# Up in three arms, one shared down: the instruction stream of TensorE in the expert loop of a hybrid decoder layer

## The chip, the cores and the metric

The kernel runs on one core of a Trainium2 chip. The time is device microseconds (us) of one execution; runs of one kernel mostly agree within 0.3%. A profile is one further execution, recorded by the hardware profiler. PE is TensorE (PEld its weight loads, PEldq what its sequencer does alone: branches, register work, waits), DVE VectorE, ACT ScalarE, POOL GpSimd, SP SyncE, which issues most DMAs.

## The reference

One decoder layer over 16 meta tokens and 1024 tokens, width 1024, float32: a diagonal state-space mixer and a sliding-window attention side by side, merged and added; then a mixture of 32 experts, of which each token takes four; then a norm. The stage that is changed is the experts:

```python
logits = (h @ router_w + router_b)
top_vals, top_idx = lax.top_k(logits, 4)
gates = softmax(top_vals)
# for each expert e, for the rows routed to it:
up = x @ w_up[e] + b_up[e]                       # 1024 -> 2048
act = clamped_swiglu(up[:, :1024], up[:, 1024:])
y = (act @ w_down[e] + b_down[e]) * gate         # 1024 -> 1024
# summed over each token's four rows, added to h, and normed
```

How many rows an expert gets depends on the data; 4096 (token, expert) pairs fall on 32 experts, 128 each in the mean.

## The kernel before

The mixers, their merge and the router run first. Then a loop of passes, one pass for each expert: the first 31 in a hardware loop (`pe.Fori(0, E_N - 1)`, L1272), the last unrolled behind it. A pass holds up to 192 rows, 128 as a first part and up to 64 as a rest. Each engine has its own program and its own loop; they meet at semaphores.

In a pass PE does `up` (L1224): 16 columns of 128 of the 2048 outputs, 8 blocks of the contraction each, so 128 float32 products with the weights as the stationary operand and the turned rows `x_T` as the moving one, of 128, 160 or 192 columns. The page counts 256 matmuls and 256 weight loads for these 128 products, as a float32 product is two of each. DVE and ACT drain, clamp and gate the result and split it into a high and a low part (`act_hl`, and `w_hi`, `lo_arena` for the weights of down). Then PE does `down` in four quarters (DN_CH): for the first 128 rows three products for each of two blocks and two halves of the output (L1246 to L1248, into banks 4 and 5), for the rest rows two products (L1253, L1254, into banks 6 and 7). Between the first and the second quarter PE turns the rows of the next pass (`turn_x`, L1204 and L1208). SP fetches the weights of later passes whenever a buffer comes free, POOL gathers and scatters rows.

Which of three codes a pass takes is decided on PE by the number of rows n, read at the pass's head:

```python
with pe.If(n < P + 1):          # L1260: 128 rows, no rest products
    up(p, P); down(p, False, ahead)
with pe.If(n > P):              # L1263
    with pe.If(n < P + 33):     # L1264: 160 rows
        up(p, P + 32); down(p, True, ahead)
    with pe.If(n > P + 32):     # L1267: 192 rows
        up(p, PASS); down(p, True, ahead)
```

Each arm is written out in full, one behind the other in PE's program, and holds its own down. A 128-row pass runs the first arm and jumps (L1263) to the loop's end; a 160-row pass jumps at L1260 over the first arm, and at its own end (L1267) over the third; L1272 closes the loop. The order of the work on PE is the order in which the code is written.

Of the kernel before, what the change touches and what calls it, by code (L numbers as in the profile page):

```python
# [20 lines left out]

# [2 lines left out]

# [3 lines left out]
P = 128  # L29
# [12 lines left out]
KT = D // P  # L42
# [12 lines left out]
E_N = 32  # L55
# [10 lines left out]
PASS = 192  # L66
# [66 lines left out]
def build_trunk(nc, x, meta_tokens, mix_norm_g, w_in, ssm_a_re, ssm_a_im, ssm_log_dt, ssm_b_re, ssm_b_im,  # L133
# [52 lines left out]
    with ExitStack() as ctx:  # L186
# [6 lines left out]
        bank = [ctx.enter_context(nc.psum_tensor(f"bank{i}", [P, 512], F32)) for i in range(8)]  # L193
# [371 lines left out]
        def sb(name, shape, dt=F32):  # L565
            return ctx.enter_context(nc.sbuf_tensor(name, shape, dt))[:]
# [4 lines left out]
        act_hl = sb("act_hl", [P, KT, 2 * PASS], F32R)  # L571
# [4 lines left out]
        w_hi = [sb(f"w_hi{b}", [P, 2, D], F32R) for b in range(DN_CH)]  # L576
# [16 lines left out]
        def up_chunk(c):  # L593
            n = c % RING
            return raw_up[c // RING][:, n * CHW:(n + 1) * CHW].rearrange("p (k f) -> p k f", f=512)

        def down_chunk(d, low=False):
            return (lo_arena if low else raw_down)[:, d * CHW:(d + 1) * CHW].rearrange("p (k f) -> p k f", f=D)
# [100 lines left out]
        def landed(engine, p, c):  # L699

            before_it = sum(len(chunks[m]) for m in range(NPRE) if slot_of[m] == c)
            engine.wait_ge(w_landed[c], p * 16 + 16 * (before_it + 1))
# [424 lines left out]
        def experts_pe(pe):  # L1127
# [4 lines left out]
            for s in range(NTOK + 4):  # L1132
                if s < NTOK:
                    t = s
                    for c in range(4):
                        if t == 0:
                            n = chunk_of[("out", c)]
# [4 lines left out]
                        for k in range(KT):  # L1142
                            ins = pe.matmul(bank[2 * (t % 2) + c // 2][:, (c % 2) * CH:(c % 2 + 1) * CH], m_T[:, k, t * P:(t + 1) * P], w[:, k, :],  # L1143
                                            start=(k == 0), stop=(k == KT - 1))
                        if c % 2:
                            ins.then_inc(h_ready, 1)
                if 1 <= s <= NTOK:
# [6 lines left out]
                    for c in range(2):  # L1154
                        for a in range(4):
                            ins = pe.transpose(bank[4 + c][:, a * P:(a + 1) * P], hf_rows[t % 2][:, (4 * c + a) * P:(4 * c + a + 1) * P], ident)
                        ins.then_inc(hf_turned, 1)
                if 2 <= s < NTOK + 2:
# [6 lines left out]
                    for k in range(KT):  # L1165
                        ins = pe.matmul(bank[6][:, 0:E_N], hf_T[t % 2][:, k, :], rout_w[:, k, :], start=(k == 0), stop=(k == KT - 1))
# [22 lines left out]
            for a in range(4):  # L1189
                ins = pe.transpose(bank[0][:, a * P:(a + 1) * P], raw_bias[:, a, :], ident)  # L1190
# [5 lines left out]
            def turn_x(p):  # L1196

                pe.wait_ge(gathered, p * 32 + 32)
                for b in range(4):
                    if not (isinstance(p, int) and p == 0):  # L1200
                        pe.wait_ge(up_drained, p * 8 + b - 3)
                    for a in range(2):
                        k = slice((2 * b + a) * P, (2 * b + a + 1) * P)
                        pe.transpose(bank[b][:, a * PASS:a * PASS + P], gat[0][:, k], ident)  # L1204
                for b in range(4):
                    for a in range(2):
                        k = slice((2 * b + a) * P, (2 * b + a + 1) * P)
                        ins = pe.transpose(bank[b][:, a * PASS + P:(a + 1) * PASS], gat[1][:, k], ident[0:PB, 0:PB])  # L1208
                    ins.then_inc(x_turned, 1)

            def up(p, rows):

                for u in range(UNITS):
                    m = u // 2
                    if u == 0:
                        pe.wait_ge(x_stored, p * 4 + 4)
                    if u >= 4:
                        pe.wait_ge(up_drained, p * UNITS + u - 3)
                    for a in range(2):
                        f = (u % 2) * CH + a * P  # L1220
                        for k in range(KT):
                            if u % 2 == 0 and a == 0 and k % 4 == 0:
                                landed(pe, p, 2 * m + k // 4)
                            ins = pe.matmul(bank[u % 4][:, a * PASS:a * PASS + rows], up_chunk(2 * m + k // 4)[:, k % 4, f:f + P],  # L1224
                                            x_T[:, k, 0:rows], start=(k == 0), stop=(k == KT - 1))
                            if u % 2 and a and k == 3:
                                ins.then_inc(pe_done, 1)
                    ins.then_inc(pe_done, 1)

            def down(p, rest, ahead):  # L1230

                for d in range(DN_CH):
                    if d == 1 and ahead:
                        turn_x(p + 1)
                    pe.wait_ge(lo_done, p * 4 + d + 1)
                    if d == 0:
                        pe.wait_ge(y_done, p + 1)
                    pe.wait_ge(a_done, p * 8 + 2 * d + 2 + 4)
                    low = down_chunk(d, low=True)
                    for kk in range(2):  # L1240
                        k = 2 * d + kk
                        first, last = k == 0, k == KT - 1
                        for c in range(2):
                            cs = slice(c * 512, (c + 1) * 512)
                            o = bank[4 + c][:, :]
                            pe.matmul(o, act_hl[:, k, 0:P], w_hi[d][:, kk, cs], start=first, stop=False)  # L1246
                            pe.matmul(o, act_hl[:, k, 2 * P:3 * P], w_hi[d][:, kk, cs], start=False, stop=False)  # L1247
                            ins = pe.matmul(o, act_hl[:, k, 0:P], low[:, kk, cs], start=False, stop=last)  # L1248
                        if rest:
                            for c in range(2):  # L1250
                                cs = slice(c * 512, (c + 1) * 512)
                                o = bank[6 + c][:, :]
                                pe.matmul(o, act_hl[:, k, P:2 * P], w_hi[d][:, kk, cs], start=first, stop=False)  # L1253
                                ins = pe.matmul(o, act_hl[:, k, P:2 * P], low[:, kk, cs], start=False, stop=last)  # L1254
                    ins.then_inc(pe_done, 1)

            def pe_pass(p, ahead):

                n = pe.value_load(over_row[0:1, bass.ds(p * 4 + 3, 1) if not isinstance(p, int) else slice(4 * p + 3, 4 * p + 4)], min_val=0, max_val=SEQ)
                with pe.If(n < P + 1):  # L1260
                    up(p, P)
                    down(p, False, ahead)
                with pe.If(n > P):  # L1263
                    with pe.If(n < P + 33):  # L1264
                        up(p, P + 32)
                        down(p, True, ahead)
                    with pe.If(n > P + 32):  # L1267
                        up(p, PASS)
                        down(p, True, ahead)

            turn_x(0)
            with pe.Fori(0, E_N - 1) as p:  # L1272
                pe_pass(p, True)
            pe_pass(E_N - 1, False)
            n = pe.value_load(over_row[0:1, 2:3], min_val=0, max_val=NOVER)
            with pe.If(n > 0):
                with pe.Fori(0, NOVER) as q:
                    with pe.If(q < n):
                        turn_x(q + E_N)
                        up(q + E_N, PASS)  # L1280
                        down(q + E_N, True, False)

        block = ctx.enter_context(nc.Block())

# [404 lines left out]
        def _(pe):  # L1689
# [201 lines left out]
            for c in range(4):  # L1891
                for kind, (name, rhs, c0) in enumerate(((("glu", c), gy_T, 0), (("glu", c), gy_T, 0),
# [3 lines left out]
                    for g in range(4):  # L1896
# [6 lines left out]
                        for k in range(kt):  # L1903
                            ins = pe.matmul(bank[u % 8][:, :], w[:, k, f:f + P], rhs[:, k, c0 + (g % 2) * 512:c0 + (g % 2 + 1) * 512],  # L1904
                                            start=(k == 0), stop=(k == kt - 1))
                        ins.then_inc(mix_ready, 1)
            experts_pe(pe)

# [25 lines left out]
```

## Time and profile before

| | |
|---|---|
| median of 3 runs | 3124.72 us (3118.41 to 3133.17) |
| profiled execution | 3124.85 us, its span 3123.0 us |
| PE busy | 2806.8 us, 90% of the span, 15843 matmuls |
| PEld busy | 2278.3 us, 73% |
| DVE, ACT, POOL busy | 40%, 24%, 13% |
| mean granted PE clock | 0.935 |
| DMA | 529.49 MB, mean 170 GB/s |
| first up product to the last pass's end | about 1375 to 3036 us |

Busy is the time an engine works on data; branches and waits are not in it. "Idle before" is an engine's idle time ahead of a group of instructions, and the name behind the arrow is what ended it; "issue" there means that the engine waited for nothing the profile shows. A row of instructions that stand on a source line has their count and the shortest, the median and the longest duration. The queue named "instruction" carries the engines' own programs.

### The profile page before, as it was taken

The page shows a single profiled execution, that of the slowest core. Times are in us where ns is not written, and L with a number is a line of the kernel's source. Part 1 is how long each engine was busy: PE and PEld are TensorE (multiplying, and loading weights), DVE is VectorE, ACT ScalarE, POOL GpSimd, SP SyncE. Part 2 cuts the span into 40 slices and gives each one's busy share as a digit, 9 for nine tenths or more (in the row PEclk, how much of TensorE's full clock was granted, in tenths as well). Part 3 has the DMA queues.
Part 4 walks back from the last instruction along what each step waited for, and adds up shares of the span by engine and source line. Part 5 has one row for each costly group of instructions (what it writes and reads, how often), then busy time and mean ns, then how long its engine had stood idle before and what let it go on. Part 6 is the DMA issues. An engine that isn't in the chain of part 4 may idle for free.

```text
span 3123.0 us, 42624 instructions
## 1 busy us (share of the span) xinstructions
PE 2806.8 (90%) x15843; PEld 2278.3 (73%) x15844; DVE 1254.1 (40%) x2614; ACT 756.2 (24%) x1227; POOL 408.1 (13%) x463
## 2 busy tenths in 40 slices
PE   6988879999999999968998998998989989999880
PEld 4666557777544448758898898998888989989770
DVE  3133322333211113344463564654445546646336
ACT  2110032332200002212232232332222323323221
POOL 1546310000000000220111010110100110110000
PEclk9999988999999999869999999999999999999995
DMA  5201100000011122356796797886768878978527
GB/s 156 63 25 30 41 14 14 13 0 13 17 38 41 41 82 76 122 190 230 266 330 220 248 335 269 305 293 212 270 237 284 278 266 310 332 249 300 185 83 303
DMA packets 248315, 529.49 MB, mean 170 GB/s; under 512 B 29586, under 2 KB 61842, under 8 KB 248147
## 3 DMA queue, kind: packets, MB, share of 16 engines
q1 hardware_dynamic: 207888, 462.01, 41.9%
q0 software_dynamic: 21504, 55.37, 5.4%
q10 hardware_dynamic: 18754, 9.52, 1.3%
q8 instruction: 148, 2.42, 0.3%
q14 instruction: 21, 0.16, 0.0%
HBM read 492.60 MB, written 42.63 MB: 171 GB/s over the span
## 4 chain that ended last, share of the span: by engine, by line
PE 86%; issue 5%; DVE 3%; DMA 2%; ACT 1%; ACTq 1%; POOL 1%; SPq 0%; POOLq 0%; DVEq 0%
PE bank L1224 33%; PE bank L1904 11%; PE bank L1858 4%; PE bank L1246 4%; PE bank L1247 4%; PE bank L1248 4%; PE bank L1143 4%; PE bank L1763 3%; PE bank L1847 3%; PE bank L1727 2%; PE bank L1781 2%; PE bank L1880 2%; PE bank L1254 2%; PE bank L1253 2%; PE bank L1882 1%
## 5 line engine op out<-in xcount | busy, mean ns | idle before, releaser
L1224 PE MATMUL bank<-arena,ring 128*128 128x128 f32 (+2 forms) x4096 | 545.0, 298 | 104.1 <-issue 104.1
L1224 PEld LDWEIGHTS bank<-arena,ring 128*128 128x128 f32 x4096 | 541.5, 201 | 111.2 <-issue 109.7
L1224 PE MATMUL bank<-arena 128*128 128x128 f32 (+2 forms) x4096 | 512.7, 287 | 0.0
L1224 PEld LDWEIGHTS bank<-arena 128*128 128x128 f32 x4096 | 509.7, 191 | 0.0
L1029 DVE TENSOR_SCALAR arena<-bank,arena 128x192 f32<-128x192 f32 x512 | 189.4, 411 | 484.8 <-PE bank L1224 483.8
L1904 PE MATMUL bank<-arena,ring 128*128 128x512 f32 x768 | 331.7, 595 | 0.8 <-issue 0.8
L1015 DVE TENSOR_TENSOR lo_arena<-arena,w_hi 128x2048 fp32r<-128x2048 f32 x128 | 292.0, 2281 | 0.0
L1904 PEld LDWEIGHTS bank<-arena,ring 128*128 128x128 f32 x768 | 146.6, 191 | 185.5 <-issue 185.5
L861 ACT ACTIVATE w_hi<-arena 128x2048 fp32r<-128x2048 f32 x128 | 242.6, 1895 | 0.0
L806 POOL DMA_INDIRECT y_rows_dram<-arena x64 | 62.4, 976 | 1264.5 <-ACT arena L893 1143.8
L1246 PE MATMUL bank<-w_hi,act_hl 128*128 128x512 f32 x512 | 206.8, 404 | 0.0
L1247 PE MATMUL bank<-w_hi,act_hl 128*128 128x512 f32 x512 | 200.7, 392 | 0.0
L1248 PE MATMUL bank<-lo_arena,act_hl 128*128 128x512 f32 x512 | 199.7, 390 | 0.0
L871 ACT ACTIVATE act_hl<-arena 128x384 fp32r<-128x384 f32 x128 | 67.0, 523 | 417.0 <-DVE arena L1044 417.0
L464 DVE COPY arena<-bank 128x256 f32<-128x256 f32 x128 | 54.3, 424 | 260.4 <-PE bank L1869 260.4
L867 ACT ACTIVATE arena<-arena 128x384 f32<-128x384 f32 x128 | 67.2, 525 | 364.5 <-DVE arena L1029 364.4
L1078 DVE TENSOR_TENSOR arena<-bank,arena 64x512 f32<-64x512 f32 x64 | 41.0, 678 | 276.7 <-ACT arena L888 276.7
L1858 PE MATMUL bank<-arena,ring 128*128 128x512 f32 x256 | 146.0, 670 | 0.0
L888 ACT ACTIVATE arena<-bank 64x512 f32<-64x512 f32 x64 | 34.6, 590 | 405.8 <-PE bank L1254 234.7
L394 ACT ACTIVATE arena<-arena 128x272 f32<-128x272 f32 x128 | 66.7, 521 | 262.4 <-DVE arena L466 262.4
L1763 PE MATMUL bank<-arena,ring 128*128 128x512 f32 x256 | 126.3, 633 | 0.0
L1143 PE MATMUL bank<-ring,arena 128*128 128x256 f32 x512 | 116.4, 390 | 1.6 <-DVE arena L507 1.6
(331 smaller groups left out, 3460.2 us busy)
## 6 DMA issues: line engine op xcount, KB each, us to landing
ring<-in_w_up_dram SPq DMA_DIRECT2D x128, 1024.0 KB, 6.9
arena<-in_w_up_dram SPq DMA_DIRECT2D x128, 1024.0 KB, 6.7
arena<-in_w_down_dram SPq DMA_DIRECT2D x128, 1024.0 KB, 6.1
arena<-y_rows_dram SPq DMA_DIRECT2D x8, 2048.0 KB, 17.1
ring<-in_w_in_dram SPq DMA_DIRECT2D x15, 1024.0 KB, 5.5
arena<-in_x_dram SPq DMA_DIRECT2D x16, 512.0 KB, 9.1
ring<-in_w_ssm_glu_dram SPq DMA_DIRECT2D x8, 512.0 KB, 4.1
ring<-in_w_attn_o_dram SPq DMA_DIRECT2D x4, 1024.0 KB, 5.7
```

Source lines behind the costliest of these rows:

```text
L861: act.activation(w_hi[d], down_chunk(d), ACT.Copy).then_inc(hi_done, 1)
L1015: dve.tensor_tensor(down_chunk(d, low=True), down_chunk(d), w_hi[d], ALU.subtract).then_inc(lo_done, 1)
L1029: ins = dve.tensor_scalar(dst[:, a, :], src[:, a, :], bias_now[j][:, f:f + 1], LIMIT, ALU.add, ALU.min)
L1143: ins = pe.matmul(bank[2 * (t % 2) + c // 2][:, (c % 2) * CH:(c % 2 + 1) * CH], m_T[:, k, t * P:(t + 1) * P], w[:, k, :], start=(k == 0), ...
L1224: ins = pe.matmul(bank[u % 4][:, a * PASS:a * PASS + rows], up_chunk(2 * m + k // 4)[:, k % 4, f:f + P], x_T[:, k, 0:rows], start=(k == 0) ...
L1246: pe.matmul(o, act_hl[:, k, 0:P], w_hi[d][:, kk, cs], start=first, stop=False)
L1247: pe.matmul(o, act_hl[:, k, 2 * P:3 * P], w_hi[d][:, kk, cs], start=False, stop=False)
L1248: ins = pe.matmul(o, act_hl[:, k, 0:P], low[:, kk, cs], start=False, stop=last)
L1763: ins = pe.matmul(pre_bank(NKV + n)[:, :], slot(("q", ft // 2))[:, k, (ft % 2) * P:(ft % 2 + 1) * P], hn_T[:, k, META + h * 512:META + (h ...
L1847: pe.matmul(bank[i % 2][:, 0:2 * P], q, k[0:HD + 1, bass.ds((it * 2 + half) * P + META, 2 * P)], start=True, stop=True)
L1858: ins = pe.matmul(bank[6 + n % 2][:, :], slot(("gs", 0))[:, k, (n // 2) * P:(n // 2 + 1) * P], hn_T[:, k, META + (n % 2) * 512:META + (n % ...
L1904: ins = pe.matmul(bank[u % 8][:, :], w[:, k, f:f + P], rhs[:, k, c0 + (g % 2) * 512:c0 + (g % 2 + 1) * 512], start=(k == 0), stop=(k == kt ...
```

## The change

PE's three arms now hold `up` alone, in the order 192, 160, 128 rows, and one `down` follows them for all sizes. In each quarter of that down the rest products stand ahead of the main ones, under a branch on n (L1240). The loop and the unrolled last pass both have this form; the code ahead of the loop and the programs of all other engines are as they were.

```diff
-            def down(p, rest, ahead):
+            def down(p, n, ahead):
 
                 for d in range(DN_CH):
                     if d == 1 and ahead:
                         turn_x(p + 1)
                     ...
                     low = down_chunk(d, low=True)
+                    with (pe.If(n > P) if n is not None else nullcontext()):
+                        for kk in range(2):
+                            k = 2 * d + kk
+                            for c in range(2):
+                                cs = slice(c * 512, (c + 1) * 512)
+                                o = bank[6 + c][:, :]
+                                pe.matmul(o, act_hl[:, k, P:2 * P], w_hi[d][:, kk, cs], start=(k == 0), stop=False)
+                                pe.matmul(o, act_hl[:, k, P:2 * P], low[:, kk, cs], start=False, stop=(k == KT - 1))
                     for kk in range(2):
                         ...
-                        if rest:
-                            for c in range(2):
-                                cs = slice(c * 512, (c + 1) * 512)
-                                o = bank[6 + c][:, :]
-                                pe.matmul(o, act_hl[:, k, P:2 * P], w_hi[d][:, kk, cs], start=first, stop=False)
-                                ins = pe.matmul(o, act_hl[:, k, P:2 * P], low[:, kk, cs], start=False, stop=last)
                     ins.then_inc(pe_done, 1)
 
             def pe_pass(p, ahead):
 
                 n = pe.value_load(...)
-                with pe.If(n < P + 1):
-                    up(p, P)
-                    down(p, False, ahead)
+                with pe.If(n > P + 32):
+                    up(p, PASS)
                 with pe.If(n > P):
                     with pe.If(n < P + 33):
                         up(p, P + 32)
-                        down(p, True, ahead)
-                    with pe.If(n > P + 32):
-                        up(p, PASS)
-                        down(p, True, ahead)
+                with pe.If(n < P + 1):
+                    up(p, P)
+                down(p, n, ahead)
```

In PE's program, between the first and the second arm, there stood (before) the end of the 128-row arm's down and the head of the 160-row arm:

```order
L1248 MATMUL bank<-lo_arena,act_hl 128x512
L1260 UNCONDITIONAL_BRANCH
L1263 COMPARE_AND_BRANCH
L1264 COMPARE_AND_BRANCH
L1216 REGISTER_ALU
L702 ISA
L1224 MATMUL bank<-arena,ring 128x160 x36
```

There now stands the end of the 192-row arm's up and the head of the 160-row arm:

```order
L1224 MATMUL bank<-arena 128x192 x16
L1262 UNCONDITIONAL_BRANCH
L1264 COMPARE_AND_BRANCH
L1265 COMPARE_AND_BRANCH
L1216 REGISTER_ALU
L702 ISA
L1224 MATMUL bank<-arena,ring 128x160 x36
```

The down that stood there has moved behind the third arm, where PE's program now goes from the 128-row up into it (L702 and L1218 set registers, L1235 to L1238 wait for the split activations and weights):

```order
L1224 MATMUL bank<-arena 128x128 x16
L1267 UNCONDITIONAL_BRANCH
L1235 REGISTER_ALU
L1237 REGISTER_ALU
L1238 ISA
L1240 COMPARE_AND_BRANCH
L1246 MATMUL bank<-w_hi,act_hl 128x512
L1247 MATMUL bank<-lo_arena,act_hl 128x512
```

L1246 and L1247 are the rest products there, and L1254 to L1256 the main ones. An unconditional branch that leads to the next instruction has no counterpart in the trace.

At the loop's end there stood on PE the rest products of the 192-row arm:

```order
L1254 MATMUL bank<-lo_arena,act_hl 128x512
L1267 UNCONDITIONAL_BRANCH
L1272 REGISTER_ALU
L1272 COMPARE_AND_BRANCH
L1259 TENSOR_LOAD arena
```

There now stands the last main product of the shared down; L1272 closes the loop as before, and what follows it is the unrolled pass:

```order
L1255 MATMUL bank<-w_hi,act_hl 128x512
L1256 MATMUL bank<-lo_arena,act_hl 128x512
L1272 REGISTER_ALU
L1272 COMPARE_AND_BRANCH
L1261 TENSOR_LOAD arena
```

The whole of the loop body lies between `TENSOR_LOAD` of n at its head and L1272, and is shorter by two downs.

## Rows read from the trace of the kernel before

**Rows 1.** Groups of PE by line and shape: busy, mean ns, idle before.

```profile
L1224 PE MATMUL bank<-arena,ring 128*128 128x128 f32 x2304 | 278.5, 286 | 58.7 <-issue 58.7
...
L1224 PE MATMUL bank<-arena,ring 128*128 128x160 f32 x1536 | 221.8, 308 | 32.9 <-issue 32.9
...
L1224 PE MATMUL bank<-arena,ring 128*128 128x192 f32 x256 | 44.7, 340 | 12.5 <-issue 12.5
```

**Rows 2.** Timeline of PE at eight places: start, us, line, count, idle before.

```profile
1369.49 1.94 PE L1204 MATMUL bank<-consts,arena 128*128 128x128 f32 x8 [21.53 <-DMA arena<-hf_dram,arena]
...
1374.94 20.17 PE L1224 MATMUL bank<-arena,ring 128*128 128x160 f32 x128 [2.46 <-issue]
...
1503.81 17.40 PE L1224 MATMUL bank<-arena,ring 128*128 128x128 f32 x128 [6.00 <-issue]
...
1589.36 14.45 PE L1224 MATMUL bank<-arena,ring 128*128 128x128 f32 x128
...
1665.32 0.50 PE L1246 MATMUL bank<-w_hi,act_hl 128*128 128x512 f32 x1
...
1685.41 0.40 PE L1254 MATMUL bank<-lo_arena,act_hl 128*128 128x512 f32 x1
...
1696.37 19.89 PE L1224 MATMUL bank<-arena,ring 128*128 128x160 f32 x128 [10.56 <-issue]
...
2424.32 16.30 PE L1224 MATMUL bank<-arena,ring 128*128 128x128 f32 x128 [8.46 <-issue]
```

**Rows 3.** Branches by source line, whole run: count, ns shortest/median/longest.

```profile
L1260 PEldq COMPARE_BRANCH  x32: 77/80/6608, 1370.7 to 2975.3; - x32
...
L1263 PEldq COMPARE_BRANCH  x32: 73/218/250, 1374.5 to 2981.0; - x32
...
L1272 PEldq COMPARE_BRANCH  x31: 79/218/6522, 1432.5 to 2974.5; - x31
```

**Rows 4.** Single branches, and one register instruction behind up, by source line.

```profile
L1260 PEldq COMPARE_BRANCH  x1: 3763/3763/3763, 1370.7 to 1370.7; - x1
...
L1235 PEldq ALU_OP  x1: 32/32/32, 1663.0 to 1663.0; - x1
...
L1267 PEldq COMPARE_BRANCH  x1: 3882/3882/3882, 1681.5 to 1681.5; - x1
...
L1272 PEldq COMPARE_BRANCH  x1: 4754/4754/4754, 1685.5 to 1685.5; - x1
...
L1260 PEldq COMPARE_BRANCH  x1: 4697/4697/4697, 1691.2 to 1691.2; - x1
...
L1272 PEldq COMPARE_BRANCH  x1: 5411/5411/5411, 2133.3 to 2133.3; - x1
...
L1260 PEldq COMPARE_BRANCH  x1: 6608/6608/6608, 2139.6 to 2139.6; - x1
```

**Rows 5.** DMA queues of the whole run: packets, MB, share.

```profile
q8 instruction: 148, 2.42, 0.3%
```

**Rows 6.** Windows: us, busy (count) of PE, PEld, DVE, ACT, POOL, clock, DMA.

```profile
843.84:898.41 54.57, 54.57 (x129) 24.20 (x128) 6.66 (x9) 4.19 (x5) 0.00 (x0) 1.00 0.12 39
```

**Rows 7.** DMA queues, 1555 to 1630 us: all there is ahead of the issues.

```profile
q1 hardware_dynamic: 10081, 23.07, 87.2%
q0 software_dynamic: 964, 2.34, 9.5%
```

**Rows 8.** DMA queues, 1630 to 1697 us, the instruction queue.

```profile
q8 instruction: 9, 0.15, 1.0%
```

**Rows 9.** DMA queues, 2126 to 2127 us, the instruction queue.

```profile
q8 instruction: 1, 0.02, 6.7%
```

**Rows 10.** Windows behind a 128-row pass and behind a gap, columns as in rows 6.

```profile
1589.36:1594.36 5.00, 5.00 (x46) 5.00 (x45) 2.10 (x5) 4.67 (x7) 0.43 (x1) 1.00 0.92 372
...
1696.37:1701.37 5.00, 5.00 (x20) 5.00 (x21) 0.00 (x0) 0.00 (x0) 2.27 (x3) 0.54 0.05 4
```

**Rows 11.** DMA queues, 1368 to 1374 us, the instruction queue.

```profile
q8 instruction: 1, 0.02, 1.4%
```

More of the change, by code:

```diff
@@ L23 @@
 import math
-from contextlib import ExitStack
+from contextlib import ExitStack, nullcontext
 import concourse.bass as bass
@@ L1280, in experts_pe @@
                         up(q + E_N, PASS)
-                        down(q + E_N, True, False)
+                        down(q + E_N, None, False)
         block = ctx.enter_context(nc.Block())
```

## The prediction

> **What bounds the kernel now.** I read the page's busy shares first (PE 90%), then the idle time of PE by shape of instruction, then the pass boundaries in the timeline, then the branches by source line, and last the queue that carries PE's own instructions. The expert stage runs from 1375 to 3036 us and PE is the only engine without slack there. PE's one idle term is 58.7 + 32.9 + 12.5 = 104.1 us ahead of L1224, the first product of up, all "issue" [rows 1]: no semaphore, no data. The counts there give the passes: 2304/128 = 18 of 128 rows, 1536/128 = 12 of 160, 256/128 = 2 of 192. All 14 gaps lie where a pass begins, and all but the first behind a 160- or 192-row pass: 128 behind 128 starts without a gap (1589.36), 160 behind 160 after 10.56 us, 128 behind 160 after 6.00 or 8.46 [rows 2].
>
> The cause is in the branches. A taken one costs 0.22 us in the median, whole arms being jumped (L1263 never over 0.25), but L1260 and L1272 reach 6.6 and 6.5 [rows 3]. At 1681 to 1696 three in a row take 3.88, 4.75 and 4.70 [rows 4]; they start at 1681.5, PE's last product ends at 1685.41 + 0.40 and the next starts at 1696.37 [rows 2]. So 14.87 us pass on the sequencer, 13.33 in branches and 1.54 in the rest, and 4.3 are covered by what PE has queued.
>
> Long branches fetch code. Queue q8 brought 148 packets of 16.4 KB [rows 5]; between two such packets 129 + 128 instructions ran [rows 6]. I call 256 instructions a block. In 75 us of 128-row passes q8 brings none [rows 7], in one 160-row pass and its boundary nine [rows 8]. Counted in PE's order (an fp32 product is two loads and two matmuls, any other one of each) the loop body has 2121 instructions: head 5, arms 661, 725 and 725, five branch and counter instructions. Where the q8 packets of the whole run fall in that order sets the block borders: the head stands about 20 (18 to 27) instructions inside its block (estimate). Number the blocks from there. A 128-row pass uses 0, 1, 2 and the tail in 8; 3 and 9 come along, since on entering a block the next one is fetched. Six blocks stay. A 160-row pass uses 0, 2 to 5 and 8, with 1, 6 and 9 fetched ahead: nine do not stay. I replayed all 31 loop passes with a ring in which the next block takes the slot behind the current one and a missed target the slot after that. With eight slots it gives every long branch of the trace from the second loop-back on, and no other; with seven or nine at this head position it does not. The sharpest case is the first 192-row pass: the block behind the tail is fetched at 2126 [rows 9], and the loop-back to the head then misses with 5.41, the next jump with 6.61 [rows 4]. The fetch beyond the end pushed out the head.
>
> **The change part by part.** Work: none added. The matmuls are the same, only the rest products of a quarter stand ahead of its main ones, on the same engine, with the quarter's pe_done at the same place. The order of DVE, ACT, POOL and SP is unchanged, so are all waits. DMA runs at 0.92 in 128-row passes [rows 10]; slower passes give it room.
>
> Branches: a 128-row pass gets four taken branches at L1240 and one more forward jump. Each would be 0.22 us if its target stays, and the sequencer is 4.3 us ahead at that place, so I cost them at nothing; without that cover 18 x 4 x 0.22 + 14 x 4 x 0.08 = 20 us.
>
> Code: the loop body shrinks to 1782 instructions: head 5, three up arms of 521 with their three branches to 1571, the shared down to 1782. 7 x 256 = 1792, so it would fill seven blocks, but the head stands 20 inside its block: the last 10 instructions (7 to 17) lie in an eighth. Eight slots hold eight blocks. But entering the eighth asks for a ninth, and that takes the slot of the head. The replay then gives three misses in every pass, whatever its size: nine blocks go round in eight slots. For 128 rows they are the loop-back, L1262 over the first arm and L1264 over the second. For 160 the loop-back, L1262 and L1267 into down. For 192 the loop-back, L1265 and L1267.
>
> The price of a miss: five single ones are 3.88, 4.75, 4.70, 5.41 and 6.61 [rows 4], mean 5.07. I take the mean, since the new misses come in chains like these; the ends are 3.9 and 6.6.
> 128 rows: 3 x 5.07 + 1.54 - 4.3 = 12.45 us of gap.
> 160: at the loop-back 2 x 5.07 + 1.54 - 4.3 = 7.4; at L1267 the sequencer is less far ahead (the instruction behind up, L1235, at 1663.0, PE there at 1665.32 [rows 2, 4], 2.3 us), so 5.07 - 2.3 = 2.8.
> 192: 5.07 + 1.54 - 4.3 = 2.3, and 2 x 5.07 - 2.6 = 7.5 behind up.
> Clock: behind a gap the granted clock is 0.54 of full speed for 5 us, 1.00 where PE ran on [rows 10]; that is the lower level, 1.2 GHz. The first half of a 128-row up then takes 17.40 or 16.30 instead of 14.45 [rows 2], 2.4 us more in the mean; I add 2.4 for each gap at a loop-back and 1 for the short ones behind up.
> After: 18 x (12.45 + 2.4) = 267; the 10 passes of 160 behind a loop-back (12 without the first and the unrolled last) x 9.8 = 98; 12 x (2.8 + 1) = 46; 2 x (2.3 + 1.5 + 7.5 + 1.5) = 26. Sum 437 us.
> Removed: the 104.1 us without the first gap (2.46 [rows 2]) and the last, which stay (I take 5 us for both) = 99, and 12 x 2.4 = 29 of clock. Sum 128.
> Net +309. The profiled execution took 3124.85 (span 3123.0), 0.1 above the median 3124.72: 3434, say **3430 us**. With 3.9 per miss the net is about +190 (3315), with 6.6 about +450 (3575); all misses at the longest is unlikely, so this case's own range is 3315 to 3530.
>
> The Trainium skill, "Runtime: NRT & Kernel Launch", section "Instruction fetch mechanics", says that a taken branch whose target is outside the current two-page window forces a fetch. Here the trace disagrees: L1263 jumps over 1450 instructions in at most 0.25 us [rows 3]; by that rule a 128-row pass would already miss at L1263 and L1272 and now three times, 18 x 5.07 = 91 us more.
>
> **The rivals.**
> *All blocks stay (faster).* It is decided at one point: whether the fetch of the ninth block is issued before the sequencer takes the loop-back, some 0.7 to 1.6 us after it enters the eighth (7 to 17 instructions at two per 0.23 us). If it is not, all eight blocks stay in eight slots and no branch misses. Then 99 + 29 = 128 us go, less a first filling: 3000. For it: at the start of the loop the head's block was entered in sequence when the gather let PE go on (1369.49 [rows 2]), 1.2 us before the jump L1260 at 1370.7 (3.76 us [rows 4]), and q8 brought one packet there, not two [rows 11]; the fetch ahead was dropped. Against it: in ten of the eleven 160-row passes of the loop the tail's block is left after two instructions, the block behind it is fetched all the same, and the head is missed (at 1685.5: 4.75 [rows 4]).
> The same section of the Trainium skill gives TensorE's instruction memory 2048 instructions; by that figure alone 1782 fit and this rival holds. No run here yet shows a loop between six and nine blocks.
> *Some passes only (slower).* The fetch ahead comes in time in about half of the passes: 437/2 - 128 = +90, 3215. For it: the moments lie close. Against: the same code at the same rate should decide alike each time.
> *The branches inside down cost their time*, with all blocks kept: 3000 + 20 = 3020. Against it: the 4.3 us of lead.
>
> **How the numbers follow.** Three misses per pass 0.68, some passes 0.08, all stay 0.22 (with or without the branches), anything else 0.02. The predicted time is that of the first, 3430. The cases have both signs, and 3315 to 3530 holds about two thirds; to hold eight in ten the range has to reach the other end, 2985 to 3530. A measurement of this kernel can tell about 0.5% (16 us) from no change. Faster: 0.22 and a part of "some passes", 0.24. Within 0.5%: 0.02. Slower: 0.74.
>
> **What would show it.** If right: q8 has about 29 + 31 x 9 + 10 = 320 packets; L1272 and L1262 are long (4 to 6 us) in every pass, L1264 in 128-row ones, L1267 in the others; every 128-row pass is preceded by an issue gap of 10 to 15 us; issue ahead of L1224 is about 310 us (18 x 12.45 + 10 x 7.4 + 2 x 2.3 + 5); a new idle term of 12 x 2.8 + 2 x 7.5 = 49 us stands at the start of down behind the longer arms. L1240 stays at 0.2 us and causes no gap. If all stays, q8 has about 50 packets, L1272 is never over 0.3 us and the issue term falls below 10 us. Wrong in the step of the head's place would be a q8 packet stream that begins at other instructions than before; wrong in size would be misses outside 3.8 to 6.6 us.

## The result, and the profile after

The changed kernel takes 3010.34 us (median of 4 runs, 3004.38 to 3013.49) against 3122.43 us of the kernel before (4 runs): a ratio of 0.963, interval 0.960 to 0.966. It is faster by 112 us, where 3430 was forecast and 3000 given as the rival "all blocks stay". The profiled execution took 3007.61 us, its span is 3005.8 against 3123.0.

The page of the changed kernel: busy engines, the queue of PE's own instructions (packets, MB, share), the chain by engine.

```profile
PE 2777.4 (92%) x15843; PEld 2255.7 (75%) x15844; DVE 1253.9 (42%) x2614; ACT 756.2 (25%) x1227; POOL 411.6 (14%) x463
...
q8 instruction: 50, 0.82, 0.1%
...
PE 90%; DVE 3%; issue 2%; DMA 2%; ACT 1%; ACTq 1%; POOL 1%; SPq 0%; POOLq 0%; DVEq 0%
```

The instruction packets fell from 148 [rows 5] to 50, where 320 were forecast for three misses per pass. PE does the same 15843 matmuls in 29.4 us less (2806.8 before), and "issue" fell from 5% of the chain to 2%.

PE of the changed kernel by line and shape (busy, mean ns, idle before), the answer to [rows 1]:

```profile
L1224 PE MATMUL bank<-arena,ring 128*128 128x128 f32 x2304 | 260.2, 275 | 0.0
...
L1224 PE MATMUL bank<-arena,ring 128*128 128x160 f32 x1536 | 216.4, 304 | 12.8 <-issue 10.3 <-DVE arena L1020 2.4
...
L1246 PE MATMUL bank<-w_hi,act_hl 128*128 128x512 f32 x224 | 90.9, 406 | 5.9 <-DVE act_hl L1050 5.9
...
L1224 PE MATMUL bank<-arena,ring 128*128 128x192 f32 x256 | 41.9, 326 | 0.0
```

The idle time ahead of the first up product was 58.7 + 32.9 + 12.5 = 104.1 us and is now 12.8. The first product of down (L1246, a rest product) waits 5.9 us, which it did not before. With the faster clock the account is - 91.3 + 5.9 - 29.4 = - 114.8 of the span's - 117.2 us.

Where the 12.8 and 5.9 us lie, PE's timeline of the changed kernel (start, us, line, count, idle before):

```profile
1372.73 20.15 PE L1224 MATMUL bank<-arena,ring 128*128 128x160 f32 x128 [2.42 <-DVE arena L1020]
...
1412.58 0.49 PE L1246 MATMUL bank<-w_hi,act_hl 128*128 128x512 f32 x1 [2.31 <-DVE act_hl L1050]
...
1728.74 14.45 PE L1224 MATMUL bank<-arena,ring 128*128 128x128 f32 x128
...
2862.76 19.26 PE L1224 MATMUL bank<-arena,ring 128*128 128x160 f32 x128 [6.81 <-issue]
...
2900.86 0.50 PE L1246 MATMUL bank<-w_hi,act_hl 128*128 128x512 f32 x1 [1.46 <-DVE act_hl L1050]
```

In this execution gaps stand only in the first two passes and in the unrolled last one. The pass at 1728.74 is a 128-row pass behind a 160-row pass; in the kernel before such a pass began 6.00 or 8.46 us late [rows 2].

Branches of the changed kernel by line, whole run (count, ns shortest/median/longest), the answer to [rows 3]; L1272 is still the loop's end, L1262 jumps over the first arm, L1267 into down:

```profile
L1240 PEldq COMPARE_BRANCH  x128: 65/208/212, 1412.5 to 2910.7; - x128
...
L1262 PEldq COMPARE_BRANCH  x32: 68/208/5900, 1368.5 to 2852.6; - x32
...
L1267 PEldq COMPARE_BRANCH  x32: 72/76/4425, 1407.7 to 2896.8; - x32
...
L1272 PEldq COMPARE_BRANCH  x31: 67/208/332, 1428.8 to 2851.8; - x31
```

The loop-back L1272 is never over 0.33 us, 6.5 before. The three long ones of L1262 and of L1267 are those of the two first passes and the last.

The instruction queue of the changed kernel at 1368 to 1431, 1431 to 1493 and 2850 to 2925 us, the answer to [rows 8]:

```profile
q8 instruction: 6, 0.10, 0.8%
...
q8 instruction: 7, 0.11, 0.9%
...
q8 instruction: 8, 0.13, 0.7%
```

Between 1493 and 2850 us, 29 passes of all three sizes, the table of queues has no row for q8: nothing is fetched. The clock follows. Windows of the changed kernel (us, busy and count of PE, PEld, DVE, ACT, POOL, clock, DMA), one 128-row pass and all the passes without a fetch:

```profile
1536.44:1577.74 41.30, 41.30 (x321) 39.02 (x320) 26.04 (x47) 14.78 (x17) 5.18 (x6) 1.00 0.93 336
...
1495.14:2862.76 1367.62, 1360.77 (x9634) 1279.21 (x9632) 755.14 (x1366) 451.01 (x513) 165.36 (x176) 1.00 0.84 296
```

The granted clock is 1.00 in both, the upper level of 2.4 GHz, against 0.54 behind a gap before [rows 10]. A 128-row pass takes 41.30 us from first to first product, with its four taken branches at L1240.

And the kernel before, over one of its undisturbed 128-row passes, in the same view:

```profile
1589.36:1630.66 41.30, 41.30 (x322) 39.01 (x320) 25.93 (x47) 16.05 (x18) 5.20 (x6) 1.00 0.96 336
```

It is 41.30 us there too: moving the rest products ahead and putting them under a branch neither cost nor gave anything there. What the change gave is that the other passes became like this one.

### The profile page after: what moved, and what is told of

It is laid out like the page before. It is cut to its first block, busy times and chain, and to the rows that moved or that the text cites. A ratio compares the mean times of both kernels' runs of the same rounds, so it can differ in the third digit from the quotient of the medians.

```text
span 3005.8 us, 42801 instructions
## 1 busy us (share of the span) xinstructions
PE 2777.4 (92%) x15843; PEld 2255.7 (75%) x15844; DVE 1253.9 (42%) x2614; ACT 756.2 (25%) x1227; POOL 411.6 (14%) x463
## 4 chain that ended last, share of the span: by engine, by line
PE 90%; DVE 3%; issue 2%; DMA 2%; ACT 1%; ACTq 1%; POOL 1%; SPq 0%; POOLq 0%; DVEq 0%
PE bank L1224 34%; PE bank L1904 11%; PE bank L1858 4%; PE bank L1254 4%; PE bank L1255 4%; PE bank L1256 4%; PE bank L1143 4%; PE bank L1763 4%; PE bank L1847 3%; PE bank L1727 2%; PE bank L1781 2%; PE bank L1246 2%; PE bank L1880 2%; PE bank L1247 2%; PE bank L1882 2%
## 5 line engine op out<-in xcount | busy, mean ns | idle before, releaser
L1224 PE MATMUL bank<-arena,ring 128*128 128x128 f32 (+2 forms) x4096 | 518.5, 289 | 12.8 <-issue 10.3
L1224 PEld LDWEIGHTS bank<-arena,ring 128*128 128x128 f32 x4096 | 516.9, 193 | 16.2 <-issue 13.8
L1904 PEld LDWEIGHTS bank<-arena,ring 128*128 128x128 f32 x768 | 146.8, 191 | 185.3 <-issue 185.3
L1254 PE MATMUL bank<-w_hi,act_hl 128*128 128x512 f32 x512 | 203.9, 398 | 0.0
L1256 PE MATMUL bank<-lo_arena,act_hl 128*128 128x512 f32 x512 | 199.5, 390 | 0.0
```

## The experiments

The prediction said that the last of the loop's 1782 instructions lie in an eighth block of 256, and that entering it brings a ninth, which pushes out the loop's head. Nothing of the kind was seen. Two explanations were open. *Too late*: the eighth block is entered, but the loop jumps back before the ninth is asked for. *Edge*: the loop ends before the eighth block begins, so that nothing asks for a ninth. A third was that loops of up to eight blocks simply stay. All of these can be tried without touching the loop: waits on a semaphore that is already there, put once ahead of it, move its start within the blocks. In the diffs the count is twice the number of instructions, as two such waits become one instruction (the profile of the first run below has 42901 instructions against 42801). As a replay I use the ring of eight slots as the prediction has it, and nothing else.

### 100 instructions ahead of the loop

```diff
+            for _ in range(200):
+                pe.wait_ge(over_in, 16)
             turn_x(0)
             with pe.Fori(0, E_N - 1) as p:
```

> The changed kernel with 100 extra waits of TensorE's queue put once ahead of its loop over passes; the loop's own code is unchanged, it only starts 100 instructions later, so that its last block of 256 instructions (the eighth counted from the block of its head) holds some 110 of its instructions instead of some 10. Theory A (the prediction's step was right on the order of the blocks, but the fetch of the ninth block is dropped when the loop jumps back so soon after entering the eighth): now the ninth block is fetched in every pass and takes the place of the head's; three jumps per pass miss at 4 to 4.5 us each as the prediction had it, 3010 + 31 x 13 = about 3415 us, some 9 fetches of instructions per pass (about 300 more packets than the 50 of the changed kernel), idle ahead of the first up product about 10 us per pass. Theory B (a loop that touches eight blocks stays, whatever lies behind it): 3010 to 3020 us, packets 50 to 55, idle ahead of the first up product 10 to 15 us in all.

Measured: 3447.18 us, ratio 1.103 [1.099, 1.107] to the kernel before. With 100 waits of no effect, the changed kernel loses its gain and 323 us more. Its page, PE by shape, and its branches (L1274 is the loop's end here):

```profile
q8 instruction: 316, 5.18, 0.7%
...
L1224 PE MATMUL bank<-arena,ring 128*128 128x128 f32 x2304 | 302.4, 301 | 250.0 <-issue 250.0
...
L1224 PE MATMUL bank<-arena,ring 128*128 128x160 f32 x1536 | 233.9, 319 | 95.5 <-issue 95.5
...
L1262 PEldq COMPARE_BRANCH  x32: 75/6376/6758, 1367.0 to 3299.0; - x32
...
L1274 PEldq COMPARE_BRANCH  x31: 67/5499/5700, 1426.0 to 3298.2; - x31
```

Of the 31 passes in the loop 92 branches take over 1 us, three in each (two in the first, which has no loop-back ahead of it), and they are those that the replay gives: loop-back, L1262 and L1264 in a 128-row pass, loop-back, L1262 and L1267 in a 160-row one, loop-back, L1265 and L1267 in the 192-row ones. So the third explanation falls: this same loop of 1782 instructions does not stay when its last 100 or so lie in the eighth block (some 110 with the head where the prediction put it, 90 to 95 with the place found below). The forecast for this case, 3430 us and 320 packets, holds for this kernel. *Edge* and *too late* both allow it.

### 236 instructions, meant as a control

Measured: 3172.31 us, ratio 1.015 [1.011, 1.019], 162 us more than the changed kernel. What was expected fell for both theories, and with it the one thing they shared, that the head stands some 20 instructions inside its block. The queue, and the two branches at the end of a pass that become long (L1267 jumps into down, L1274 is the loop's end):

```profile
q8 instruction: 140, 2.29, 0.3%
...
L1267 PEldq COMPARE_BRANCH  x32: 73/76/4792, 1421.7 to 3055.6; - x32
...
L1274 PEldq COMPARE_BRANCH  x31: 67/208/5866, 1442.8 to 3013.3; - x31
```

Here 33 branches of the 31 passes are long: L1267 and the loop-back in each of the eleven 160-row passes, L1262 in the pass behind such a one (the last, of 192 rows, apart) and in the first; in a 128-row pass behind another there is none. The replay gives these 33 and no other if the head stands 231 to 241 instructions inside its block. With seven slots it gives 92 at any such place, with nine no more than 2. With 236 taken off that is - 5 to 5 in the changed kernel, and below 0 the replay would miss there. So it is 0 to 5, not 20, and 1782 instructions end 5 to 10 short of the eighth block.

### 4 and 16 instructions

> The changed kernel with 4 extra waits of TensorE's queue once ahead of its loop over passes. From the fetches of the run with 236 extra waits, the loop's head stands 0 to 5 instructions into its block in the changed kernel, not some 20 as the prediction took it: its 1782 instructions would then end 5 to 10 instructions short of the eighth block. Theory 'edge' (the loop never enters the eighth block, so nothing asks for a ninth; the order of the blocks is as in the prediction): 4 more instructions are still held, at least for most of that range; 3010 us, 50 to 51 instruction packets, no fetch in passes 2 to 30; if the head is at 5 or the count is off by one or two, 3420 to 3450 us. Theory 'too late' (the eighth block is entered, but the loop jumps back before the fetch of the ninth is asked for): 3010 us as well.

> The changed kernel with 16 extra waits of TensorE's queue once ahead of its loop, 12 instructions more than in the run with 4. Theory 'edge': the loop's last 5 to 12 instructions now lie in the eighth block; entering it asks for the ninth, which takes the head's place: three misses per pass as with 100 extra waits, 3420 to 3450 us, 300 or more instruction packets. Theory 'too late': with so few instructions in the eighth block the loop jumps back within 1 to 2 us, and the fetch of the ninth isn't asked for: 3010 us, about 50 packets.

Measured: with 4, 3007.56 us, ratio 0.963 [0.961, 0.966]. With 16, 3193.66 us (3174.65 and 3212.67), ratio 1.023 [1.017, 1.029]. The queue with 4 and with 16:

```profile
q8 instruction: 50, 0.82, 0.1%
...
q8 instruction: 171, 2.80, 0.4%
```

Twelve instructions that do nothing cost 186 us: the edge lies between them, as *edge* had it. But 3193.66 is far from the 3420 to 3450 that it gave. Single branches of the run with 16: L1240 of the last quarter, and the loop's end L1274 behind it, for a 128-row, a 160-row and another 128-row pass:

```profile
L1240 PEldq COMPARE_BRANCH  x1: 213/213/213, 1553.8 to 1553.8; - x1
...
L1274 PEldq COMPARE_BRANCH  x1: 208/208/208, 1555.9 to 1555.9; - x1
...
L1240 PEldq COMPARE_BRANCH  x1: 68/68/68, 1688.9 to 1688.9; - x1
...
L1274 PEldq COMPARE_BRANCH  x1: 4926/4926/4926, 1693.4 to 1693.4; - x1
...
L1240 PEldq COMPARE_BRANCH  x1: 208/208/208, 2094.4 to 2094.4; - x1
...
L1274 PEldq COMPARE_BRANCH  x1: 6108/6108/6108, 2097.0 to 2097.0; - x1
```

The way from that L1240 to the loop's end takes some 4.5 us in each 160- and 192-row pass, where the sequencer goes at PE's pace, and the loop-back missed in all 12 of these that have one behind them. It takes 2.1 to 2.2 us in 16 of the 18 passes of 128 rows, where the skipped products let the sequencer run ahead, and there the loop-back hit. In the two others it took 2.65, and the loop-back missed. So both theories hold a part: the edge decides whether the ninth block can be asked for, and with 6 to 11 instructions behind the edge (1782 + 16 and the head's 0 to 5, less 1792) the time of that way goes with whether it is, in all 30 passes that jump back. No run varies that time alone. This is the prediction's rival "some passes only", which it put at 3215 us.

### The parts of the change, and dead code

Each arm with its own down again, all else as changed:

```diff
                 with pe.If(n > P + 32):
                     up(p, PASS)
+                    down(p, n, ahead)
                 with pe.If(n > P):
                     with pe.If(n < P + 33):
                         up(p, P + 32)
+                        down(p, n, ahead)
                 with pe.If(n < P + 1):
                     up(p, P)
-                down(p, n, ahead)
+                    down(p, n, ahead)
```

> One part of the change undone: each of the three arms of up has its own copy of down again (with the rest products ahead of the others and under a branch in each quarter, and in the order 192, 160, 128 rows, as in the changed kernel). The loop's code is then some 2240 instructions. Theory 'room' (all that the change gains is that the loop's instructions stay on the engine): the misses of the kernel before come back, at least one or two of over 3 us per pass, 3100 to 3450 us, and over 140 instruction packets. Theory 'order' (the gain of 113 us is from the shorter way through the arms, the rest products ahead of the others and the branches): 3010 to 3040 us.

Measured: 3387.29 us, ratio 1.084 [1.080, 1.087], 285 packets. All of the change but the shared down makes the kernel slower than before, by 263 us: the misses are more than before, 81 long branches against 30, and whatever the branches inside down and the other order of arms bring, it is less than that. So the gain of the change needs the shared down.

A fourth arm that no pass takes:

```diff
                 with pe.If(n < P + 1):
                     up(p, P)
+                with pe.If(n > SEQ - 1):
+                    up(p, P)
                 down(p, n, ahead)
```

> The changed kernel with a fourth copy of the 128-row arm of up between the arms and down, under a condition that no pass of these data meets (more than 1023 rows): it adds 523 instructions to the loop's code, of which a pass executes two. Theory 'length' (the loop's length in instructions decides, since blocks are fetched by entering the one ahead of them): the loop lies over nine to ten blocks and three to four jumps per pass miss, 3400 to 3550 us, 300 or more instruction packets. Theory 'touched' (only blocks that are executed are fetched, and these are as many as before, the jump over the dead arm costing about 0.2 us): 3010 to 3030 us.

Measured: 3688.74 us, ratio 1.180 [1.176, 1.185], the slowest of all. Its queue, and the branch over the dead arm (L1269):

```profile
q8 instruction: 347, 5.69, 0.8%
...
L1269 PEldq COMPARE_BRANCH  x32: 4687/5686/7707, 1414.6 to 3579.4; - x32
```

The jump over the dead arm misses in all 32 passes, so a pass has four misses. *Length* has the cause right and the size too low (3400 to 3550): L1269 comes right ahead of down, where little of it is covered, and PE sits idle for 70 + 140 us ahead of down's first products in addition to 352 ahead of up. Code that is never executed costs 680 us here.

### The gain without the change

The kernel before with the 160-row arm taken out; nothing of the change is in it.

```diff
                 with pe.If(n > P):
-                    with pe.If(n < P + 33):
-                        up(p, P + 32)
-                        down(p, True, ahead)
-                    with pe.If(n > P + 32):
-                        up(p, PASS)
-                        down(p, True, ahead)
+                    up(p, PASS)
+                    down(p, True, ahead)
```

> The kernel before with its 160-row arm taken out: passes of 129 to 160 rows run the 192-row arm. Nothing of the change is in it (each of the two arms has its own down, the rest products behind the others, no branch inside down); its loop has about 1394 instructions, six blocks. The 11 passes of 160 rows in the loop take a 192-row pass's time, 61.7 instead of 54.9 us, +75 us, and the last, unrolled one about +7. Theory 'room': all misses inside the loop go, 91 us of idle time ahead of the first up products and about 30 us of throttled clock behind it come back: 3123 - 121 + 82 = 3084 us, between 3065 and 3100, 45 to 55 instruction packets. Theory 'the order and the branches of the changed kernel bring it': 3123 + 82 = 3205 us, or, if the misses alone go and the clock stays, 3114.

Measured: 3080.56 us (3079.87 to 3081.36), ratio 0.987 [0.985, 0.989]: 3.4 us from the 3084 that *room* gave. The queue, PE where 160 and 192 rows now run, and the loop's end (L1268 here):

```profile
q8 instruction: 47, 0.77, 0.1%
...
L1224 PE MATMUL bank<-arena,ring 128*128 128x192 f32 x1792 | 302.3, 332 | 8.1 <-issue 6.1 <-DVE arena L1020 2.0
...
L1268 PEldq COMPARE_BRANCH  x31: 76/208/343, 1430.4 to 2922.3; - x31
```

Twelve passes compute 32 rows more than before, and the kernel is still faster by 42 us, because its loop stays.

And the kernel before with nothing but 120 instructions ahead of its loop:

> The kernel before with nothing changed but 120 extra waits of TensorE's queue once ahead of its loop. Theory 'edge' (eight blocks of 256 instructions are held in a ring; entering one asks for the one behind it, which takes the place of the oldest; where the loop's jumps stand against the edges of blocks decides which miss): walked through the sequence of pass sizes with the head 120 to 125 instructions into its block, 20 jumps of the first 31 passes miss, against 29 in the kernel before; 9 misses less at 91 us + 29 us for 27 late first up products, about 4.4 us each, give 3122 - 40 = 3082 us (3070 to 3100), and some 25 instruction packets less than 148. The 192-row pass at some 2080 us, free of waits in the kernel before, then waits once. Theory 'length only' (2121 instructions don't fit, wherever they lie): 3122 us, or some 5 us more for the waits themselves.

Measured: 3064.85 us (3060.06 to 3068.11), ratio 0.981 [0.978, 0.983]: faster than before by 60 us, and below the range given. The page's queue, PE by shape, and the branch that the replay said would begin to miss:

```profile
q8 instruction: 122, 2.00, 0.3%
...
L1224 PE MATMUL bank<-arena,ring 128*128 128x128 f32 x2304 | 273.1, 283 | 29.4 <-issue 29.4
...
L1224 PE MATMUL bank<-arena,ring 128*128 128x160 f32 x1536 | 217.9, 305 | 15.6 <-issue 15.6
...
L1264 PEldq COMPARE_BRANCH  x14: 68/70/3812, 1375.5 to 2922.0; - x14
```

The replay gave 19 misses in the 31 passes, without the first loop-back; 18 are there, each where it was given (one L1260 hit instead), and the first 192-row pass misses at L1264. The idle time ahead of up is 53.3 us instead of 104.1, and PE's busy time 2797.1 instead of 2806.8: 60.5 us together. The size was off probably because four of the nine misses that go are those of L1260, the last of a chain, where little of them is covered. *Length only* falls.

### A better version

The unrolled last pass runs code of its own, which has to be fetched. Here the loop runs all 32 passes:

```diff
                     if d == 1 and ahead:
-                        turn_x(p + 1)
+                        with pe.If(p < E_N - 1):
+                            turn_x(p + 1)
...
-            with pe.Fori(0, E_N - 1) as p:
+            with pe.Fori(0, E_N) as p:
                 pe_pass(p, True)
-            pe_pass(E_N - 1, False)
```

> A version that may beat the changed kernel: the loop runs all 32 passes (the turning of the next pass's rows inside down is put under a branch that the last pass does not take), and the unrolled last pass is gone. In the changed kernel the last pass runs code that isn't on the engine: its up starts 6.8 us late, its first rest product 1.5 us late, and the clock falls behind such gaps. Theory 'edge' with the head 0 to 5 instructions into its block: the loop is 1 to 2 instructions longer and still ends short of the eighth block: 3010 - 8 = about 3000 us (2995 to 3005), about 42 instruction packets. If the two instructions reach the eighth block: 3430 us or more. If the last pass's gap was covered by waits for data anyway: 3010 us.

Measured: 2997.24 us (2987.97 to 2998.97), ratio 0.959 [0.957, 0.961], 44 packets. Since that interval meets the changed kernel's, both were run side by side:

> The changed kernel as it is, for a direct comparison with the version whose loop runs all 32 passes: 3010 us.

> The version whose loop runs all 32 passes, beside the changed kernel on the same chip. If the last pass's misses were on the path, 8 to 13 us faster than the changed kernel here too (2997 to 3002 us); if the earlier difference was chance, the same time.

Measured: 3004.01 us (3000.45 to 3013.55, 5 runs) and 2998.74 us (2996.67 to 3001.79, 5 runs). It is 5 us faster by the medians, 0.2%, less than the 8 to 13 expected; the ranges just overlap. The last pass of this version in PE's timeline:

```profile
2855.61 17.55 PE L1224 MATMUL bank<-arena,ring 128*128 128x160 f32 x128
```

The gap of 6.81 us is gone, and with it the slow clock behind it (17.55 instead of 19.26 us). How much of that reaches the end of the kernel is near what these runs can tell, the more so as the two profiled executions of the pair (3000.45 and 2999.23 us) differ in one thing besides: the changed kernel's has no fetch in the second pass, the other's has one. Both have 44 instruction packets.

## Why the prediction was wrong, point by point

- *What bounds the kernel, and why*: held. The 104.1 us are misses of branches whose code was no longer on the engine. The kernel before with two arms shows it without the change, the moved kernel before with the same instructions.
- *The ring of eight slots of 256 instructions*: held as a replay. It gives the long branches of the runs with 100 and 236 instructions ahead of the loop one by one (92 of 92, 33 of 33), with no other, and of the moved kernel before all 18 and one that is not there. What it lacks is time: with 16 ahead of the loop it gives 92 long branches, and 44 are there.
- **The step that failed**: "the head stands about 20 (18 to 27) instructions inside its block". It stands 0 to 5 inside. The place was read from where q8's packets begin in PE's order, taken as the borders of blocks; the borders lie 13 to 27 instructions further on, and why is shown by no run. Two things that seemed to guard this step could not. The replay of the kernel before gives the same long branches with the head anywhere from 0 to 100 instructions inside its block, so its agreement there says nothing of 20. And the sign named for an error here, a q8 stream that begins at other instructions than before, does not come: the six packets between 840 and 1116 us begin within two instructions of the same places in both traces. From the wrong place followed "the last 10 instructions (7 to 17) lie in an eighth", where they end 5 to 10 short of it, and 3430 instead of 3000. The sum was decided by a margin of ten instructions in 1782, smaller than the error of the place, while the range of the place was read as if one side of the edge were certain.
- *The rival "all blocks stay", 3000 us*: near in time, by another mechanism. It was to be decided by whether the loop jumps back before the ninth block is asked for; the loop ends before it enters the eighth. That 2048 instructions fit, its other ground, falls with the run with 100.
- *"Entering the eighth asks for a ninth ... in every pass, whatever its size"*: half wrong as well. With the head where the prediction put it (16 instructions ahead of the loop) the 12 passes of 160 and 192 rows lose the head, and 16 of 18 with 128 rows do not. The true answer for that place was 3194, the rival "some passes only". What was put against it, that the same code decides alike each time, fails because a 128-row pass skips products and runs through the end twice as fast (2.2 us against 4.5). The 0.7 to 1.6 us that the prediction gave this stretch are 0.8 to 2.0 by its own rate.
- *The price of three misses per pass*: 3430 forecast, 3447 measured where they occur. The mean long branch there is 5.36 us against 5.07; idle ahead of up 350 against 310; idle at down's first products 36.8 (the row for L1246) against 49; PE's busy time 71 us above the changed kernel's (2848.1 and 2777.4) against some 85 that the sum has for the clock. So the total is nearer than its terms, by errors of both signs. In the prediction's lower end 3.9 for each of its 92 misses gives +201 and 3326, not +190 and 3315.
- *What a loop that stays gives back*: 128 us less 5, forecast 3000. Measured 91.3 us of idle and 29.4 of clock (99 and 29 forecast), 5.9 of new idle at L1246, 3010. What was undersized is the filling: in this execution the code is fetched in the first pass, again in the second, and the last pass fetches its own, 12.8 + 5.9 us in all. In the side-by-side run, without the second fetch, it is 10.5 + 3.6.
- *Branches inside down and the order of products cost nothing*: held. L1240 takes 0.21 us, and a 128-row pass 41.30 us before and after.
- *The two rules drawn on*: the loop of 1782 instructions missed 92 times when it began 100 instructions later, and branches over whole arms took 0.21 us through 29 passes without a packet on the instruction queue. The Trainium skill, "Runtime: NRT & Kernel Launch", section "Instruction fetch mechanics", gives TensorE room for 2048 instructions and says that a taken branch to a target outside a window of two pages forces a fetch. The traces agree with neither taken alone. In the same section the Trainium skill has blocks of 256 instructions that are fetched ahead in order. With that the trace of the kernel before agrees: ahead of the loop 129 + 128 instructions ran between two packets of 16.4 KB [rows 5, 6].

Why the second pass fetches again can be read from two executions of the changed kernel, the profile above and the side-by-side run. In both the first pass's jump L1262 misses. The queue during that jump (1368.5 to 1372.2 and 1367.9 to 1372.7 us), and L1262 of the second pass, each time first of the profile above, then of the side-by-side run:

```profile
q8 instruction: 1, 0.02, 2.1%
...
q8 instruction: 2, 0.03, 4.4%
...
L1262 PEldq COMPARE_BRANCH  x1: 5900/5900/5900, 1430.0 to 1430.0; - x1
...
L1262 PEldq COMPARE_BRANCH  x1: 221/221/221, 1429.9 to 1429.9; - x1
```

With one packet the block behind the head had not been asked for when the first pass jumped away; all others then lie one slot nearer to the head's, and the replay started so gives the long L1262 and L1267 of the second pass, and all 27 long branches of the loop before, where one packet came too [rows 11]. With two packets it gives none in the second pass, and none is there. Of the six profiled executions whose loop stays, five have one packet there and long branches in the second pass, and one has two packets and none. So it differs between executions of one kernel; what decides it, no run shows.

## What to carry to other kernels

Where idle time is "issue" at the end of loops or behind branches, compare the branches' longest times with their median, and count the instruction queue's packets per pass: a loop that stays has none. Then count the loop's instructions on that engine with the block behind them, and treat code that is never executed as code; sharing a tail among arms, or dropping an arm, can be worth more than what the arm saves. Where the count comes out within a few instructions of an edge, don't argue it: put waits ahead of the loop and measure on both sides, and expect any later edit ahead of the loop to move it.

## What the runs showed of the hardware that was not expected

- The place of a loop decides as much as its length. The same loop took 3008 us with 4 waits ahead of it, 3194 with 16, 3447 with 100 and 3172 with 236; the kernel before went from 3124 to 3065 us by 120.
- Whether a fetch ahead happens can hang on tenths of a microsecond: with 6 to 11 instructions behind the edge, a way of 2.2 us from the last L1240 to the loop's end left the old code in place, and one of 2.65 us did not. At the start of the loop the same kernel got the block behind the head in one execution and not in another, and where it did not, its code was fetched a second time.
- Jumping over 523 instructions that never run took 4.7 to 7.7 us in every pass, in a loop that they made longer than eight blocks.
